# Seven weight tiles loaded before the first gathered rows, a ring of eight, and the second head's search moved

### What is the reference?

```python
q = (hf @ w_query).reshape(t, PEER_HEADS, 2, PEER_HALF)
s1 = jnp.einsum('thc,hnc->thn', q[:, :, 0], keys1)
s2 = jnp.einsum('thc,hnc->thn', q[:, :, 1], keys2)
v1, i1 = lax.top_k(s1, PEER_TOPK)
v2, i2 = lax.top_k(s2, PEER_TOPK)
...
top_s, top_pos = lax.top_k(cand_s, PEER_TOPK)
idx = jnp.take_along_axis(cand_i, top_pos, axis=-1)
gate = jax.nn.softmax(top_s.astype(jnp.float32), axis=-1).astype(h.dtype)
...
act = jax.nn.gelu(jnp.einsum('thkd,td->thk', expert_u[ib], hb), approximate=False)
return jnp.einsum('thk,thkd->td', gb * act, expert_v[ib])
```

### What was edited?

The ring has eight buffers instead of ten. A buffer of its own takes seven weight tiles (four "g" and the first three "conv"), issued on the same queue behind the three constants of the stage; these jobs leave the order of the four-tile ring. The search of the second group, which stood before batch 0, is spread over batches 0 to 2 on VectorE, and its turn, exponentials and scores on TensorE and ScalarE move with it.

```diff
-RING = 10
+RING = 8
...
+EARLY = [("g", p) for p in range(KH)] + [("conv", x) for x in range(3)]
+TILES_ORDER = [("query", m) for m in range(2, 6)] + [job for b in sorted(JOBS_AT) for job in JOBS_AT[b]
+                                                     if job[0] in ("query", "g", "conv", "late") and job not in EARLY]
...
+        early = st.sb("early", [P, len(EARLY), KD, P])
+        early_in, early_used = st.sem("earlyin"), st.sem("earlyused")
...
                 sp.dma_start(spread[:], A["spread"]).then_inc(loaded, 16)
+                for e, (name, m) in enumerate(EARLY):
+                    sp.dma_start(early[:, e], late_weights(A, name, m)).then_inc(early_in, 16)
                 for n, (name, m) in enumerate(TILES_ORDER):
...
                 def arrive(name, m):
+                    if (name, m) in EARLY:
+                        pe.wait_ge(early_in, 16 * len(EARLY))
+                        return early[:, EARLY.index((name, m))], early_used
...
                 query(4)
                 query(5)
-                turn(1, 2)
-                scores(2, 2)
+                scores(2, 1)
                 scored = 3
                 for b in range(BATCHES):
+                    if b == 1:
+                        turn(1, scored)
...
                 scores_out(1)
-                exponentials(1)
                 query_out(2)
                 scores_out(2)
                 gates_spread(0)
...
                         gates_spread(b + 1)
+                    if b == 0:
+                        exponentials(1)
...
-                for g in range(2):
-                    keys_found(g)
-                    experts_found(g)
-                    picks_found(g)
-                    picks_taken(g)
-                    gates_taken(g)
+                keys_found(0)
+                experts_found(0)
+                picks_found(0)
+                picks_taken(0)
+                gates_taken(0)
                 for b in range(BATCHES):
                     g, at = b // PER, b % PER
                     products(b)
+                    if b == 0:
+                        keys_found(1)
+                        experts_found(1)
+                    elif b == 1:
+                        picks_found(1)
+                    elif b == 2:
+                        picks_taken(1)
+                        gates_taken(1)
```

More of the change, by code:

```diff
@@ L2049 @@
 _jobs()
-TILES_ORDER = [("query", m) for m in range(2, 6)] + [job for b in sorted(JOBS_AT) for job in JOBS_AT[b] if job[0] in ("query", "g", "conv", "late")]
+EARLY = [("g", p) for p in range(KH)] + [("conv", x) for x in range(3)]
+TILES_ORDER = [("query", m) for m in range(2, 6)] + [job for b in sorted(JOBS_AT) for job in JOBS_AT[b]
+                                                     if job[0] in ("query", "g", "conv", "late") and job not in EARLY]
 def late_weights(A, name, m):
@@ L2133, in head_of, with finished @@
             return g % H
+        def finished(engine, name, m):
+            if (name, m) in EARLY:
+                engine.wait_ge(early_used, EARLY.index((name, m)) + 1)
+            else:
+                n = place_of[name, m]
+                engine.wait_ge(w_used[n % U], turns + n // U + 1)
         def place(b):
@@ L2188, in arrive @@
                 def arrive(name, m):
+                    if (name, m) in EARLY:
+                        pe.wait_ge(early_in, 16 * len(EARLY))
+                        return early[:, EARLY.index((name, m))], early_used
                     n = place_of[name, m]
                     pe.wait_ge(w_ready[n % U], 16 * (turns + n // U + 1))
-                    return n % U
+                    return core.w.tiles[:, n % U], w_used[n % U]
                 def query(m):
                     half, r, side = m // QUERIES, m % QUERIES // 2 + m // QUERIES * H, m % 2
-                    u = arrive("query", m)
+                    w, used = arrive("query", m)
                     if r >= 2 and side == 0:
@@ L2200, in query @@
                     for k in range(KD):
-                        last = nc.tensor.matmul(ps[:, 4, side * HT:(side + 1) * HT], core.w.tiles[:, u, k],
+                        last = nc.tensor.matmul(ps[:, 4, side * HT:(side + 1) * HT], w[:, k],
                                                 hn[:, k, half * HT:(half + 1) * HT], start=k == 0, stop=k == KD - 1)
-                    last.then_inc(w_used[u], 1)
+                    last.then_inc(used, 1)
                 def scores(r, taken_before):
@@ L2266, in output_gate @@
                 def output_gate(p):
-                    u = arrive("g", p)
+                    w, used = arrive("g", p)
                     if p >= 2:
@@ L2270, in output_gate @@
                     for c in range(KD):
-                        last = nc.tensor.matmul(ps[:, 6 + p % 2, 0:HT], core.w.tiles[:, u, c], xn[:, c], start=c == 0, stop=c == KD - 1)
-                    last.then_inc(w_used[u], 1)
+                        last = nc.tensor.matmul(ps[:, 6 + p % 2, 0:HT], w[:, c], xn[:, c], start=c == 0, stop=c == KD - 1)
+                    last.then_inc(used, 1)
                 def conv_product(x):
-                    u, (p, part) = arrive("conv", x), (x // 3, x % 3)
+                    (w, used), (p, part) = arrive("conv", x), (x // 3, x % 3)
                     if x == 0:
@@ L2283, in conv_product @@
                     for c in range(KD):
-                        last = nc.tensor.matmul(o, core.w.tiles[:, u, c], xn[:, c],
+                        last = nc.tensor.matmul(o, w[:, c], xn[:, c],
                                                 start=c == 0, stop=c == KD - 1)
-                    last.then_inc(w_used[u], 1)
+                    last.then_inc(used, 1)
                 def gate_product(m):
-                    u = arrive("late", m)
+                    w, used = arrive("late", m)
                     if m == 0:
@@ L2294, in gate_product @@
                     for c in range(KD):
-                        last = nc.tensor.matmul(ps[:, 6 + m % 2, 0:HT], core.w.tiles[:, u, c], xn[:, c], start=c == 0, stop=c == KD - 1)
-                    last.then_inc(w_used[u], 1)
+                        last = nc.tensor.matmul(ps[:, 6 + m % 2, 0:HT], w[:, c], xn[:, c], start=c == 0, stop=c == KD - 1)
+                    last.then_inc(used, 1)
                 def branches(m):
-                    u = arrive("late", BR + m)
+                    w, used = arrive("late", BR + m)
                     if m == 0:
@@ L2307, in branches @@
                         for c in range(KH):
-                            last = nc.tensor.matmul(ps[:, 6 + m % 2, side * HT:(side + 1) * HT], core.w.tiles[:, u, KH * side + c], y[:, c],
+                            last = nc.tensor.matmul(ps[:, 6 + m % 2, side * HT:(side + 1) * HT], w[:, KH * side + c], y[:, c],
                                                     start=c == 0, stop=c == KH - 1)
-                    last.then_inc(w_used[u], 1)
+                    last.then_inc(used, 1)
                 def result(m):
-                    u = arrive("late", OUT + m)
+                    w, used = arrive("late", OUT + m)
                     if m == 0:
@@ L2318, in result @@
                     for c in range(KD):
-                        last = nc.tensor.matmul(ps[:, 6 + m % 2, 0:HT], core.w.tiles[:, u, c], ga[:, c], start=c == 0, stop=c == KD - 1)
-                    last.then_inc(w_used[u], 1)
+                        last = nc.tensor.matmul(ps[:, 6 + m % 2, 0:HT], w[:, c], ga[:, c], start=c == 0, stop=c == KD - 1)
+                    last.then_inc(used, 1)
                 def late_sum():
@@ L2401, in query_out @@
                 def query_out(r):
-                    n = place_of["query", 2 * r + 1]
-                    act.wait_ge(w_used[n % U], turns + n // U + 1)
+                    finished(act, "query", 2 * r + 1)
                     if r >= 1:
@@ L2414, in output_gate_out @@
                 def output_gate_out(p):
-                    n = place_of["g", p]
-                    act.wait_ge(w_used[n % U], turns + n // U + 1)
+                    finished(act, "g", p)
                     act.activation(og[:, p], ps[:, 6 + p % 2, 0:HT], ACT.Copy).then_inc(g_copied, 1)
@@ L2422, in conv_out @@
                 def conv_out(x):
-                    n = place_of["conv", x]
-                    act.wait_ge(w_used[n % U], turns + n // U + 1)
+                    finished(act, "conv", x)
                     if x >= 3:
@@ L2429, in gate_out @@
                 def gate_out(m):
-                    n = place_of["late", m]
-                    act.wait_ge(w_used[n % U], turns + n // U + 1)
+                    finished(act, "late", m)
                     if m == KD:
@@ L2681, in convolved @@
                 def convolved(p):
-                    n, w = place_of["conv", 3 * p + 2], core.vec[:, VEC["conv"]]
+                    w = core.vec[:, VEC["conv"]]
                     dve.wait_ge(conv_copied, p + 1)
-                    dve.wait_ge(w_used[n % U], turns + n // U + 1)
```

(7 more changed lines are left out.)

### What does the profiler show before the change?

How to read it: one execution, slowest core, us unless ns; L and a number is a source line. 1 busy time by engine, 2 the same in 40 slices (tenths; PEclk the granted TensorE clock), 3 DMA queues, 4 the chain that set the end, 5 groups by cost and what they waited for, 6 DMA issues and landing times. The chain is left out here.

```text
span 3061.1 us, 28652 instructions
## 1 busy us (share of the span) xinstructions
PE 2406.3 (79%) x10580; PEld 1219.5 (40%) x10580; DVE 1379.7 (45%) x3209; ACT 545.0 (18%) x1380; POOL 731.7 (24%) x628
## 2 busy tenths in 40 slices
PE   8999698788877887789999888877767766555555
PEld 5754343333333333256878555444323323111111
DVE  4251300000000000065433776667776777777775
ACT  3131100000000000032121222221222222122221
POOL 0000000000000000012400343443344444544443
PEclk9999799999999999989999999999878888777777
DMA  4104799999999999641334999999999999999998
GB/s 150 35 14 157 303 426 426 426 427 426 427 426 426 426 426 426 294 160 60 107 105 142 416 425 425 426 426 426 404 421 426 426 427 426 425 420 422 418 424 347
DMA packets 141402, 1051.87 MB, mean 344 GB/s; under 512 B 22272, under 2 KB 25424, under 8 KB 50768
## 3 DMA queue, kind: packets, MB, share of 16 engines
q0 software_dynamic: 82944, 545.32, 42.6%
q1 hardware_dynamic: 58320, 504.73, 40.0%
HBM read 1054.16 MB, written 20.97 MB: 351 GB/s over the span
## 5 line engine op out<-in xcount | busy, mean ns | idle before, releaser
L2335 PE MATMUL psum<-peer_ring,peer_block 128*64 128x512 f32 x2040 | 629.7, 755 | 394.7 <-DVE peer_block L2665 394.5
L2182 POOL DMA_INDIRECT peer_ring<-in_peer_uv,peer_pick x512 | 593.6, 1159 | 878.5 <-PE psum L2335 661.7
L2617 DVE CUSTOM_DVE_ANT_0 peer_ring<-peer_ring,sb_rows 128x1024 f32<-128x1024 f32 x512 | 625.8, 1224 | 350.4 <-DMA peer_ring<-in_peer_uv,peer_pick 342.7
L1175 PE MATMUL psum<-ffn1w_w,sb_y 128*64 128x512 f32 x1632 | 392.0, 636 | 97.2 <-DMA ffn1w_w<-in_w_up 63.7
L2335 PEld LDWEIGHTS psum<-peer_ring,peer_block 128*64 128x64 f32 x2040 | 151.6, 164 | 778.4 <-DVE peer_block L2665 550.8
L1220 DVE TENSOR_TENSOR sb_y<-psum,sb_y 128x512 f32<-128x512 f32 x32 | 22.1, 692 | 858.5 <-ACT sb_y L1203 858.5
L1175 PEld LDWEIGHTS psum<-ffn1w_w,sb_y 128*64 128x64 f32 x1632 | 142.3, 146 | 345.6 <-issue 343.9
L1275 POOL DMA_INDIRECT expert_rows<-sb_tiles,ffn_block_tok x32 | 32.2, 1006 | 874.9 <-ACT sb_tiles L1209 848.2
L2462 ACT ACTIVATE peer_acts<-peer_dots 128x2 f32<-128x2 f32 x255 | 51.9, 203 | 1029.2 <-DVE peer_dots L2617 1029.0
L1196 PE MATMUL psum<-ffn1w_w,moe_hT 128*64 128x512 f32 x832 | 184.3, 594 | 29.1 <-DVE moe_hT L1225 29.1
L1609 PE MATMUL psum<-sb_y,sb_tiles 128*128 128x256 f32 (+1 forms) x608 | 158.5, 419 | 0.0
(11 more groups left out here) (468 smaller groups left out, 2753.5 us busy)
## 6 DMA issues: line engine op xcount, KB each, us to landing
ffn1w_w<-in_w_gate SPq DMA_DIRECT2D x52, 2048.0 KB, 38.4
ffn1w_w<-in_w_down SPq DMA_DIRECT2D x52, 2048.0 KB, 38.8
ffn1w_w<-in_w_up SPq DMA_DIRECT2D x50, 2048.0 KB, 37.2
sb_tiles<-in_w_in2b SPq DMA_DIRECT2D x56, 512.0 KB, 6.3
sb_tiles<-in_w_query SPq DMA_DIRECT2D x30, 512.0 KB, 7.7
sb_rows<-in_w_up SPq DMA_DIRECT2D x7, 2048.0 KB, 36.2
moe_w_late<-in_w_up SPq DMA_DIRECT2D x7, 2048.0 KB, 41.0
sb_tiles<-in_w_out SPq DMA_DIRECT2D x24, 512.0 KB, 3.5
```

Source lines behind the costliest of these rows:

```text
L1175: last = nc.tensor.matmul(ps[r, bank], xT[:, u, k, r], weights(slots[half], k, F, 0, F), start=k == 0, stop=k == KD - 1)
L2182: pool.indirect_dma_start(out=ring[:, slot], out_offset=None, in_=A["peer_uv"], in_offset=bass.IndirectOffsetOnAxis(ap=pick[:, i, j:j + 1] ...
L2335: last = nc.tensor.matmul(ps[PART * a:PART * a + PART, BANK[i] + c], block_of[:, b % BLOCKS, a], ring[:, slot, D + 512 * c:D + 512 * (c + 1)],
L2617: dve.tensor_tensor_reduce(ring[:, n % RING, 0:D], ring[:, n % RING, 0:D], hr[:, FAN * (i % 2) + x], 1.0, 0.0, ALU.mult, ALU.add, dots[:, ...
```

### What were the times without the change?

| what | us |
|---|---|
| median of three runs | 3064.63 (3060.86 to 3064.70) |
| span of the profiled execution, first to last instruction | 3061.1 |
| gather stage, first transfer of rows issued at | 1675.2 |
| TensorE busy, whole span | 2406.3 |
| VectorE busy, whole span | 1379.7 |
| the ring's indirect transfers, 536.9 MB from 1640 us on, share of 16 transfer engines | 90.0% |

### What happened to the run time?

Run time stayed within half a per cent, up by 0.34%.

The changed kernel is slower. The median of ten runs is 3072.49 us (3067.09 to 3078.97); ten runs of the kernel before have a median of 3063.03 us (3059.42 to 3066.06). The ratio is 1.0034, with a 95% interval of 1.0026 to 1.0042: 9.5 us more.

What follows compares the result with a forecast made beforehand. Transfer engines were taken to bound the kernel from the first gathers to the end. Tiles -8.6, norm hole +4.9, start -0.5, rare holes +1 give -3.2 us: 3061.4 us against 3064.63, range 3055 to 3070.

Steps and rivals of the forecast that it cites:

- mostly harmless in the steady stretch: Steady gather stream: two rows fewer in flight issue 4.9 us later; of 10.8 us shortest issue-to-landing, 5.9 us remain.
- the 1 us set for rare holes: Gather stream after the start: 1 us of loss for rare holes later, with a ring of eight.
- The strongest way to slower: Steady stretch: 5.9 us too little for a gather; 32 holes of 0.4 us, 13 us, 3074 us; slower over 0.2%: 0.20.
- the hole at the norm: Where TensorE holds back mixing for the second half's norm sum: existing 4.4 us loss becomes 4.9 us longer.
- The gain of the early tiles: Stage start: seven weight tiles, 3.67 MB, leave the gather stream for about 9.5 us of free transfer time; gain 8.6 us.
- The earlier release of the first buffers: Start of gathers: moving the second head's search behind the first rows frees the first two buffers some 5 us sooner.
- The net of 0.5 us set for it: Start of gathers: earlier release about pays for the two missing buffers, counted as 0.5 us of gain.

### Why was the prediction wrong?

The prediction forecast 3061.4 us; the kernel takes 3072.49 us, slower and outside the range of 3055 to 3070.

The main cause of the measured outcome is the ring of eight: put alone into the kernel before, it takes 3082.62 us against 3061.43 us, 21.2 us more, and with ten buffers (and three early tiles, the search moved) the kernel takes 3058.59 us. The greater part of the loss in the steady stretches comes from the search blocks that stand on VectorE between a batch's rows and the mixing that frees its buffers: with the same work in half blocks 11.2 of 18.5 us go, and the kernel with eight buffers takes 3060.15 us.

The step that failed is the sentence that two rows (transfers of 1.05 MB, 2.45 us each) less in flight are mostly harmless in the steady stretch, since of the shortest issue-to-landing time of 10.8 us, 5.9 us remain, "still more than two rows", and with it the 1 us set for rare holes. Measured, the steady stretches lose 18.5 us more. Two things were wrong in it. First, 5.9 us was compared with the time that two rows take to pass. The right comparison is the time of a single transfer from its issue to its landing when nothing is queued ahead of it: the shortest in the whole stage, which is taken for it here, is 5.6 us in the changed kernel and 5.3 us with the ring of eight alone. 5.9 us left hardly any margin above that floor. Second, the minimum of one window of 300 us was read as a safe distance for rare cases, though the transfers behind a search block come near it several times in each group: in the changed kernel the reissue comes 9.3 to 9.8 us after landing, on average, behind the three batches of a group with a search block, and 6.9 to 8.0 us behind the others. Between 1760 and 3000 us, without the 60 us around the norm, 43 of its 437 transfers landed within 8 us of their issue, against none of 441 before; with half blocks it was 5 of 443.

The Trainium skill's page "DMA: Bandwidth & Descriptors", section "Anatomy of one DMA — SWDGE (gpsimd) path", puts one transfer on GpSimd's path at a fixed part of about 2.0 us plus its bytes over 436 GB/s. For 1.05 MB that is an estimate of 4.4 us; the 5.3 us of the shortest transfer here lies above it, and includes 0.9 us of GpSimd's own issue.

The strongest way to slower was named with this mechanism, the time left being too little for a gather to start and land: a hole of 0.4 us about every head, 13 us, 3074 us in all. The mechanism was right; any slowdown over 0.2% had been given a chance of 0.20. That 3074 comes so near to 3072.49 us is in part luck: the steady loss was larger, 18.5 us, and the hole at the norm grew by less than forecast.

The gain of the early tiles, 8.6 us, was right in kind: the idle stretch before the first rows rose from 195 and 0 to 398 and 419 GB/s. In size it is near by the medians, though not clear of noise: adding the seven tiles to a ring of eight (the search not moved) took the median from 3082.62 to 3075.08 us, 7.5 us, four runs each.

The hole at the norm of the second half was forecast 4.9 us longer. By the rate over its 60 us it grew from 4.6 to 7.3 us, by 2.7: right in sign, over-sized. Why it grew by less than two rows was not tried.

The earlier release of the first buffers was right: forecast some 5 us sooner, the first reissue comes 1695.13 - 1672.38 = 22.8 us after the first issue instead of 29.6. The net of 0.5 us set for it was not resolved: with the second group's search put back before the first rows the kernel takes 3075.08 us, and the intervals overlap.

### What carries over to other kernels?

As this case reads it, a ring's margin is the shortest issue-to-landing time less the time that one transfer takes through an empty queue, here 10.8 less some 5.5 us, and it may be small though the first time looks long; each buffer taken away lowers it by about one transfer's time in the stream, here 2.45 us. Where the margin is short, look at what holds buffers longest, not at the mean: splitting the three 3 to 4 us search blocks of a group on the engine in the chain gave back 11 to 12 us without a byte of memory. Bytes moved out of a saturated stream into an idle stretch seem to pay nearly their transfer time (7.5 of 8.6 us, by medians alone), but not when memory for them was taken from the ring.

### What did the hardware show?

The share of the transfer engines can hide starvation. In the changed kernel the share from 2600 to 3000 us is 1.00 while the rate is 413 GB/s instead of 422; at 2660 to 2662.5 us it is 1.00 at 357 GB/s. The packet records of the changed kernel show where the time goes: a packet of 8 KB takes 309 ns in the steady stream, but some take up to 2282 ns. From 2600 to 3000 us, 444 of 20,054 packets of rows took over 400 ns, against 187 of 20,514 before, and the time beyond 309 ns adds up to 10.0 us per engine instead of 4.1. The long packets lie where the stream is thin: 278 of the 444 start in the 18 of 160 stretches of 2.5 us that moved less than 380 GB/s, and the longest starts at 2658.1 us, in the hole shown above. So packets drawn out in a thinning stream count as busy time. What draws them out, no run shows; GB/s tells it where the share does not. The Trainium skill's page "Perfetto Trace Analysis", section "Identifying the Most-Contended Engine", advises HBM utilization in place of occupancy for transfers. This trace agrees, with a share of 1.00 beside 413 GB/s.
